# An expert mixture on 8 cores: padding slots skipped by the row gathers, results scattered to rows in order of choice and token

### What is the reference?

```python
def hierarchical_moe(h, w_group_router, ..., w_gate_up, w_down):
    t = h.reshape(B * S, D)
    g_p, g_idx = lax.top_k(group_probs, 1)                        # one group of 4
    top_vals, top_idx = lax.top_k(sel_logits, TOP_K_INNER)        # two of its 8 experts
    top_w = jax.nn.softmax(top_vals, axis=-1) * g_p
    ...
    for g in range(N_EXPERT_GROUPS):
        gu = jnp.einsum('td,edf->tef', t, w_gate_up[g])
        gate, up = jnp.split(gu, 2, axis=-1)
        act = jax.nn.silu(gate) * up * combine[:, g, :, None]
        y = y + jnp.einsum('tef,efd->td', act, w_down[g])

for i in range(DEPTH):                                            # DEPTH = 2
    y = sliding_window_sink_attention(...) if i == 0 else chunked_spatial_gating(...)
    x = layer_norm(DEEPNORM_ALPHA * x + (1 + gt_m) * y, ...)
    y = hierarchical_moe(x * (1 + sc_f) + sh_f, ...)
    x = layer_norm(DEEPNORM_ALPHA * x + (1 + gt_f) * y, ...)
```

### Which lines change?

The table entries of padding become 65536, and the gathers get a bound: an index above it moves no row. A real entry is now `choice * 2048 + token`; for the gathers VectorE makes a second copy of the table with the choice taken out. The store of a whole buffer by SP becomes two indirect scatters by POOL, of 128 slots each, bounded in the same way, to row `choice * 2048 + token` of `ys`. The reading back, by POOL's indirect gathers before, becomes plain loads of 128 rows by SP, in the spatial gating and in the tail. Each layer has a table of its own. Where a row is left out, the row buffer keeps what it held; some of the buffers are zeroed once before a layer's experts. At the end of the diff stand POOL's gathers of the spatial gating, SP's store, and SP's loads of the spatial gating and of the tail.

```diff
+PAD = 65536
-    tokid_d = din("tokid", [128, NT], I32)
+    tokid_d = din("tokid", [128, 2 * NT], I32)
-    ys_d = nc.dram_tensor("ys", [8192, D], F32, kind="Internal").ap()
+    ys_d = nc.dram_tensor("ys", [2 * NT * 128, D], F32, kind="Internal").ap()
...
-            tell(dve.memset(slots[:], 0), dve_init, "pads")
+            tell(dve.memset(slots[:], PAD), dve_init, "pads")
...
                     if e >= 3:
-                        dve.wait_ge(*st_ys[e % 3].at(l, e - 3))
+                        dve.wait_ge(*st_ys[e % 3].at(l, e - 3, 1))
...
+                dve.wait_ge(*ld_slots.at(l))
+                link(dve.tensor_scalar(out=sgx[0][:, 0:64], in0=slots[:, 0:64], scalar1=float(NT * 128), scalar2=-float(NT * 128),
+                                       op0=ALU.is_ge, op1=ALU.mult))
+                dve.tensor_tensor(out=slots[:, 64:128], in0=sgx[0][:, 0:64], in1=slots[:, 0:64],
+                                  op=ALU.add).then_inc(*dve_rows.next(l, "slots"))
...
                         pool.indirect_dma_start(
                             out=hrow[e % 4][:, j, :], out_offset=None, in_=xh_d,
-                            in_offset=bass.IndirectOffsetOnAxis(ap=slots[:, 2 * e + j:2 * e + j + 1], axis=0)
+                            in_offset=bass.IndirectOffsetOnAxis(ap=slots[:, 64 + 2 * e + j:65 + 2 * e + j], axis=0),
+                            bounds_check=last_row, oob_is_err=False
                         ).then_inc(*ld_row[e % 4].next(l, e, j))
+                def give(e):
+                    s = e % 3
+                    for j in range(2):
+                        pool.wait_ge(*dve_y.at(l, e, j, 1))
+                        pool.indirect_dma_start(
+                            out=ys_d, out_offset=bass.IndirectOffsetOnAxis(ap=slots[:, 2 * e + j:2 * e + j + 1], axis=0),
+                            in_=ysb[s][:, j, :], in_offset=None, bounds_check=last_result, oob_is_err=False
+                        ).then_inc(*st_ys[s].next(l, e, j))
...
                         load_expert(l, e + 3)
+                    if e >= 1:
+                        give(e - 1)
                     hook(e)
...
-                    for k in range(2):
...
-                        pool.indirect_dma_start(
-                            out=gbuf[q % 3], out_offset=None, in_=ys_d,
-                            in_offset=bass.IndirectOffsetOnAxis(ap=idx[:, 2 * NT + c:2 * NT + c + 1], axis=0)
-                        ).then_inc(*ld_gb.next(u, k))
...
-                        sp.wait_ge(*dve_y.at(l, e - 1, 1, 1))
-                        s = (e - 1) % 3
-                        sp.dma_start(out=ys_d[(e - 1) * 256:e * 256, :].rearrange("(j p) d -> p j d", p=128),
-                                     in_=ysb[s]).then_inc(*st_ys[s].next(l, e - 1))
...
+                    for k in range(2):
+                        q = 2 * u + k
+                        if q >= 3:
+                            sp.wait_ge(*dve_comb.at(*divmod(q - 3, 2)))
+                        sp.dma_start(out=gbuf[q % 3], in_=ys_d[(k * NT + u) * 128:(k * NT + u + 1) * 128, :]
+                                     ).then_inc(*ld_gb.next(u, k))
...
+            def fetch(t):
+                for k in range(2):
+                    sp.dma_start(out=gtail[t % 6][:, k, :], in_=ys_d[(k * NT + t) * 128:(k * NT + t + 1) * 128, :]
+                                 ).then_inc(*ld_tail[t % 5].next(t, k))
```

More of the change, by code:

```diff
@@ L111, in make @@
     xd_d = nc.dram_tensor("xd", [NT * 128, D], F32, kind="Internal").ap()
-    tab_d = nc.dram_tensor("tab", [8192 + 4096, 1], I32, kind="Internal").ap()
+    tab_d = [nc.dram_tensor(f"tab{l}", [8192 + 4096, 1], I32, kind="Internal").ap() for l in range(2)]
     mod_d = nc.dram_tensor("mod", [4, D], F32, kind="Internal").ap()
     wb_d = nc.dram_tensor("wb", [2, NE, 128, 6144], BF16, kind="Internal").ap()
-    ys_d = nc.dram_tensor("ys", [8192, D], F32, kind="Internal").ap()
+    ys_d = nc.dram_tensor("ys", [2 * NT * 128, D], F32, kind="Internal").ap()
     out_d = nc.dram_tensor("out", [NT * 128, D], F32, kind="ExternalOutput").ap()
@@ L150, in make @@
         cact_rep = sb("cact_rep", [128, 8, 128], BF16)
-        ctmp = sb("ctmp", [128, 8])
         xnbf = sb("xnb", [128, 2 * D], BF16)
@@ L203, in make @@
         wsel = sb("wsel", [128, 2, NT])
-        idx = sb("idx", [128, 4 * NT], I32)
+        idx = sb("idx", [128, 2 * NT], I32)
         rb = sb("rb", [128, 32])
@@ L210, in make @@
         onesm = sb("onesm", [128, 128], BF16)
-        slots = sb("slots", [128, 96], I32)
-        tokid = sb("tokid", [128, NT], I32)
+        slots = sb("slots", [128, 128], I32)
+        tokid = sb("tokid", [128, 2 * NT], I32)
         hTr = [xnb[i].rearrange("p (k c) -> p k c", k=8) for i in range(2)]
@@ L241, in make @@
         Vaug = [sb(f"Vaug{i}", [128, 4, 65], BF16) for i in range(3)]
-        dent = sb("dent", [128, 16])
+        dent = R[:, 2544:2560]
+        ctmp = R[:, 2528:2536]
         place[0] = es
@@ L360, in make @@
         ld_gb = dsig("ld_gb", 3)
-        ld_tail = [dsig(f"ld_tail{s}") for s in range(6)]
+        ld_tail = [dsig(f"ld_tail{s}") for s in range(5)]
         st_out = dsig("st_out")
@@ L372, in make @@
         dve_route, dve_affine, dve_hTe, dve_act, dve_y = sig("dve_route"), sig("dve_affine"), sig("dve_hTe"), sig("dve_act"), sig("dve_y")
+        dve_rows = sig("dve_rows")
         dve_gprep, dve_comb, dve_v, dve_gated, dve_last = sig("dve_gprep"), sig("dve_comb"), sig("dve_v"), sig("dve_gated"), sig("dve_last")
@@ L494, in dense_dve @@
             dve.memset(A1[:], 1.0)
-            dve.memset(A0[:], 0.0)
+            dve.memset(A0[:], 0.0).then_inc(*dn_dve[l].next("zero"))
             link(dve.tensor_tensor(out=dcomb, in0=wraw, in1=wsel[:], op=ALU.subtract))
@@ L568, in dense_sp @@
                     sp.dma_start(out=xd_d[t * 128:(t + 1) * 128, :], in_=x[:, t, :]).then_inc(*dn_st[l].next(t))
+            sp.wait_ge(*dn_dve[l].at("zero"))
+            if l == 1:
+                sp.wait_ge(*dn_st[l].at(NT - 1))
+            for i in range(2 * NT):
+                sp.dma_start(out=ys_d[i * 128:(i + 1) * 128, :], in_=A0[:]).then_inc(*dn_st[l].next("zero", i))
             yield
@@ L1099, in act_program @@
             act.wait_ge(*ld_c.at())
-            act.activation(out=ctmp[:], in_=ctmp[:], func=AF.Silu).then_inc(*act_misc.next("silu"))
+            act.activation(out=ctmp, in_=ctmp, func=AF.Silu).then_inc(*act_misc.next("silu"))
             act.wait_ge(*dve_init.at("sin"))
@@ L1230, in act_program @@
                 if t == 0:
-                    act.wait_ge(*st_ys[0].at(1, 30))
-                    act.wait_ge(*st_ys[1].at(1, 31))
+                    act.wait_ge(*st_ys[0].at(1, 30, 1))
+                    act.wait_ge(*st_ys[1].at(1, 31, 1))
                 link(act.activation(out=junk[0], in_=x[:, t, :], func=AF.Identity, scale=-1.0 / D, accum_out=mvt[:, t, 0:1]))
@@ L1453, in route_c @@
                 tr = trash[:, :, ts]
-                ix = idx[:].rearrange("p (s k t) -> p s k t", s=2, k=2)
+                ix = idx[:].rearrange("p (k t) -> p k t", k=2)
                 dve.wait_ge(*pe_route.at("cnt", l, g))
@@ L1472, in route_c @@
                 link(dve.tensor_tensor(out=hi_, in0=hi_, in1=v12[:, :, ts], op=ALU.mult))
-                tell(dve.tensor_tensor(out=ix[:, 0, :, ts], in0=hi_, in1=tr, op=ALU.add), dve_route, l, g, "idx")
+                tell(dve.tensor_tensor(out=ix[:, :, ts], in0=hi_, in1=tr, op=ALU.add), dve_route, l, g, "idx")
                 if g == NG - 1:
@@ L1477, in route_c @@
                          dve_route, l, g, "flag")
-                link(dve.tensor_tensor(out=eb_, in0=eb_, in1=rk_, op=ALU.add))
-                tell(dve.tensor_tensor(out=ix[:, 1, :, ts], in0=eb_, in1=v12[:, :, ts], op=ALU.mult), dve_route, l, g, "back")
             def route(l, t):
@@ L1511, in dve_program @@
             dve.wait_ge(*act_misc.at("silu"))
-            dve.tensor_copy(out=cact_rep[:], in_=ctmp[:].unsqueeze(2).to_broadcast([128, 8, 128])).then_inc(*dve_init.next("cact"))
+            dve.tensor_copy(out=cact_rep[:], in_=ctmp.unsqueeze(2).to_broadcast([128, 8, 128])).then_inc(*dve_init.next("cact"))
             dve.memset(bqkv[:], 0.0)
@@ L1615, in down @@
                                               ).then_inc(*dve_y.next(l, e, j, nb))
+                dve.wait_ge(*dve_route.at("wsel", l, NG - 1))
+                ins = dve.memset(hrow[3], 0.0)
+                if l == 1:
+                    dve.memset(hrow[0], 0.0)
+                    ins = dve.memset(hrow[1], 0.0)
+                ins.then_inc(*dve_rows.next(l, "hrow"))
+                dve.wait_ge(*ld_slots.at(l))
[3 more added lines that the diff above has]
+                                  op=ALU.add).then_inc(*dve_rows.next(l, "slots"))
                 T(0, 0)
@@ L1755, in dve_program @@
                 if t < NT:
-                    dve.wait_ge(*ld_tail[t % 6].at(t, 1))
+                    dve.wait_ge(*ld_tail[t % 5].at(t, 1))
```

(50 more changed lines are left out.)

### What does the profiler show before the change?

How to read it: one execution, slowest core, us unless ns; L and a number is a source line. 1 busy time by engine, 2 the same in 40 slices (tenths; PEclk the granted TensorE clock), 3 DMA queues, 4 the chain that set the end, 5 groups by cost and what they waited for, 6 DMA issues and landing times.

```text
span 2343.7 us, 31163 instructions; the slowest of 8 cores (2306.2 to 2343.7 us)
## 1 busy us (share of the span) xinstructions
PE 1316.3 (56%) x9655; PEld 809.3 (35%) x9655; DVE 1218.4 (52%) x2531; ACT 645.4 (28%) x1255; POOL 458.2 (20%) x578
## 2 busy tenths in 40 slices
PE   1588777861344445352327988788861736656500
PEld 0344454540233333232213444444430524434400
DVE  2455666663244443351317667577654526555368
ACT  1344454430111111010113433443331311112123
POOL 2121020212211111010102221313111311111067
PEclk9788888885677777576758999999995877777755
DMA  9989878799899999999872889888978799999977
GB/s 149 191 149 99 111 100 122 100 100 121 92 198 230 225 217 220 195 209 192 249 148 63 151 147 138 146 145 135 131 106 229 168 247 249 248 242 260 259 241 239
DMA packets 91386, 407.96 MB, mean 174 GB/s; under 512 B 20261, under 2 KB 20261, under 8 KB 79525
## 3 DMA queue, kind: packets, MB, share of 16 engines
q0 software_dynamic: 41584, 211.43, 61.8%
q1 hardware_dynamic: 49626, 194.34, 25.6%
HBM read 449.24 MB, written 160.53 MB: 260 GB/s over the span
## 4 chain that ended last, share of the span: by engine, by line
DMA 37%; PE 22%; DVE 20%; issue 8%; another core or an unknown queue 5%; POOL 4%; ACT 3%; DVEq 1%; SPq 1%; POOLq 0%; ACTq 0%
DMA sb_W<-wb 7%; DMA sb_x<-xd 6%; PE bank L871 6%; DMA sb_W<-ys,sb_idx 3%; DMA xh<-sb_xnb 3%; PE bank L723 3%; DMA ys<-sb_hT 2%; PE bank L885 2%; DMA sb_A<-adaP 2%; DMA sb_hT<-xd 2%; DMA sb_Z<-gmlp_b_out 2%; DMA xd<-sb_hT 2%; PE bank L974 2%; PE bank L627 2%
## 5 line engine op out<-in xcount | busy, mean ns | idle before, releaser
L871 PE MATMUL bank<-sb_hT,sb_W 128*128 128x256 bf16 x1984 | 308.2, 323 | 240.1 <-DMA sb_W<-wb 188.8
L871 PEld LDWEIGHTS bank<-sb_hT,sb_W 128*128 128x128 bf16 x1984 | 222.7, 115 | 295.5 <-issue 243.8
L1593 DVE TENSOR_SCALAR sb_hT<-bank,sb_H 128x256 bf16<-128x256 f32 x256 | 127.1, 538 | 221.0 <-PE bank L853 214.4
L1158 ACT ACTIVATE sb_hT<-bank,sb_H 128x256 bf16<-128x256 f32 x256 | 130.4, 562 | 388.1 <-PE bank L853 388.1
L974 PE MATMUL bank<-sb_W,sb_Z 128*128 128x512 bf16 x512 | 138.9, 420 | 16.3 <-ACT sb_Z L1195 16.3
L1613 DVE TENSOR_TENSOR sb_hT<-bank,sb_gtbf 128x512 f32<-128x512 f32 x176 | 109.5, 682 | 70.6 <-DMA ys<-sb_hT 69.3
L1168 ACT ACTIVATE sb_R<-bank 128x512 f32<-128x512 f32 x64 | 38.2, 597 | 361.7 <-PE bank L871 361.7
L926 PE MATMUL bank<-sb_x,sb_Z 128*128 128x512 bf16 x512 | 129.7, 399 | 8.1 <-DVE sb_cact_rep L1684 5.3
L885 PE MATMUL bank<-sb_W,sb_R 128*128 128x512 bf16 x496 | 130.1, 408 | 0.0
L1088 ACT ACTIVATE sb_xnb<-sb_hT,sb_nmr,sb_rstdt 128x1024 bf16<-128x1024 f32 x32 | 39.7, 1240 | 326.2 <-DVE sb_nmr L1373 286.9
L1902 POOL DMA_INDIRECT sb_hT<-xh,sb_slots x64 | 60.8, 950 | 310.0 <-PE bank L853 251.1
(11 more groups left out here) (268 smaller groups left out, 2727.1 us busy)
## 6 DMA issues: line engine op xcount, KB each, us to landing
wb<-moe_w POOLq DMA_DIRECT2D x38, 1536.0 KB, 22.6
sb_W<-wb SPq DMA_DIRECT2D x36, 1536.0 KB, 32.5
ys<-sb_hT SPq DMA_DIRECT2D x44, 1024.0 KB, 32.6
sb_W<-moe_w POOLq DMA_DIRECT2D x26, 1536.0 KB, 25.4
ys<-sb_Z SPq DMA_DIRECT2D x20, 1024.0 KB, 31.3
sb_A<-adaP POOLq DMA_DIRECT2D x30, 512.0 KB, 11.8
sb_x<-xin SPq DMA_DIRECT2D x16, 512.0 KB, 9.8
xd<-sb_x SPq DMA_DIRECT2D x16, 512.0 KB, 44.5
```

The lines of the kernel that those rows point to most:

```text
L871: ins = pe.matmul(banks[b][:, f * 256:(f + 1) * 256], wgu[:, k, fc:fc + 128], hTe[i][:, k, :], start=(k == 0), stop=(k == 7))
L1158: ins = act.activation(out=hTe[e % 2][:, k, :], in_=banks[0][:, k2 * 256:(k2 + 1) * 256], func=AF.Identity, scale=H1[haff][:, k:k + 1], bi ...
L1593: ins = dve.tensor_scalar(out=hTe[e % 2][:, k, :], in0=banks[1][:, k2 * 256:(k2 + 1) * 256], scalar1=H1[haff_i][:, k:k + 1], scalar2=H0[ha ...
```

### How fast was the old version?

| | |
|---|---|
| time, median of three runs | 2350.28 us |
| the profiled execution's own time | 2344.72 us |
| its span, slowest core | 2343.7 us (cores: 2306.2 to 2343.7) |
| experts of layer 0, by the chain that ended last | 614 to 1146 us |
| experts of layer 1 | 1818 to 2238 us |
| tail, with no TensorE work | 2238 to 2344 us |
| busy: PE, DVE, ACT, POOL | 56%, 52%, 28%, 20% |
| bytes moved by the 16 DMA engines | 407.96 MB, mean 174 GB/s |
| the chain that ended last | DMA 37%, PE 22%, DVE 20%, issue 8% |
| results' scaling (line 1613) | x176, 109.5 us busy, 70.6 us idle before it, 69.3 of them for the store of `ys` |

### What was predicted before the run?

The prediction took DMA transfers to set the pace in the two expert stages. Savings of 80 + 65 us there and 20 us at the start of the spatial gating, 165 us off 2350, gave 2185 us, range 2100 to 2290.

### Faster or slower?

Run time went down by 10.1%.

The changed kernel takes 2107.26 us (median of four runs, 2105.23 to 2125.01); the kernel before, timed beside it, 2348.87 us. The ratio is 0.8988, 95% interval [0.8939, 0.9038]: about 242 us less. The profiled execution has a span of 2104.2 us.

What follows compares the result with a forecast made beforehand.

Steps and rivals of the forecast that it cites:

- the two expert stages were given 145 us: Expert stages: 80 us saved in the first and 65 us in the second, from fewer gathered rows and stored results.
- The change acts where transfers set the pace.: Expert stages: DMA engines busy 0.96 and 0.93 of the time, TensorE only 249.67 of 532 and 247.40 of 420 us.
- The bytes left out, 25 MB a stage: Expert stages: half the slots left out, about 8.4 MB of gathered rows and 16.8 MB of stored results in each.
- The prediction's upper bound: Expert stages: if time went with bytes, the bytes left out would save 121 and 105 us.
- POOL's queue is dearer: Stores moving from SP's to POOL's queue: 6.9 against 3.1 us per MB, leaving 47 us net saved a stage.
- The 20 us at the start of the spatial gating: Start of spatial gating: first rows, as plain loads on SP's queue, should come about 20 us sooner.
- The tail: Tail after the experts: stays as it is, VectorE busy 81.88 of its 106 us and the same bytes read.
- The way to slower: Expert stages: scatters wait behind 1.5 MB casting loads, VectorE then TensorE lack a buffer; 2400 us, chance of slower 0.10.

### Why the prediction came out as it did

The forecast was 2185 us (range 2100 to 2290), 165 us less; the kernel became 242 us faster, 2107.26 us, in the range and near its fast end. That it lies in the range is luck in part: the two expert stages were given 145 us and gained 254, and the largest piece of the gain had no term in the sum. The main cause of the measured gain was this: before the change every unused slot gathered one and the same row, row 0 of `xh` (in the second expert stage most often, as the code has it), and those slow reads held the DMA engines that all transfers share. With the kernel before changed in this alone, its padding naming rows spread over `xh` and as many bytes, packets and queues as ever, the time fell by 4.7% [4.3, 5.2], about 111 of the 242 us, and TensorE's waits for weights from 239.0 to 135.2 us. The gathers' packets, two rows in each, took 523 and 418 ns on average in the two expert stages before and 218 and 208 ns with the spread rows; SP's packets of the same size took 180 and 178 against 190 and 179 ns. With padding gathered from row 0 put back into the changed kernel it took 2264.12 us, 0.961 of the time before; with the padding of each partition gathered from a row of its own, on the same chip, 2130.14 us, 0.905.

In steps that were each run, in shares of the time before: padding spread over rows, 0.953; padding not gathered at all, 0.941; stores moved from SP to POOL's scatters, with plain reading back, but all 8,192 results still stored, 0.932; only the 4,096 real results stored, 0.899. So of 0.101, 0.047 is the repeated row, 0.033 the halved stores, 0.012 the gathers' bytes, and 0.010 the move of queue with the reading back, the last not clear of its uncertainty. The kernels down to 0.932 ran on one chip; the step to 0.899 is one between chips, and takes it that such ratios carry over.

Point by point:

- "The change acts where transfers set the pace." Right. The gain lies in the expert stages, 155 and 99 us to VectorE's last scaling of results, and TensorE's and VectorE's busy times there moved little (TensorE's from 250 to 248 and from 247 to 236 us, VectorE's by 1 us at most). TensorE's waits for weights fell from 239.0 to 54.3 us.
- The bytes left out, 25 MB a stage, were right: 50.2 MB in all. Their worth was not. The prediction's upper bound took the stage's mean rate (121 and 105 us), but that rate was itself lowered by the repeated row: 208 GB/s in the first stage, 247 with the rows spread. Measured alone, 16.7 MB of gathers from spread rows cost about 22 us (in the changed kernel, not clear of its uncertainty) to 27 us (in the one before) of the kernel's time, and 33.5 MB of stored padding about 77 us. That the upper bound's 226 us look much like the measured 254 us of both stages is chance.
- "POOL's queue is dearer", 6.9 us per MB against 3.1, was the step that failed. It divided each queue's busy share by its bytes and took the quotient for a price. With the same 67 MB of results stored and the same gathers skipped, the kernel that scatters through POOL had expert stages of 754 us together to VectorE's last scaling and 788 us to the landing of the last results, the one that stores through SP 773 and 784 us. By the prices the move would have cost about 250 us. POOL's share held the casting loads and the slow reads of row 0; spreading those rows lowered it by 167 us of all 16 engines at the same packets and bytes.
- The 20 us at the start of the spatial gating, from plain loads in place of gathers, came and were spent again. From the landing of the last results to the first matmul it was 75 us before and 60 us after, and the first two tiles took 20.70 and 30.59 us in place of 14.04 and 46.10. But the last scatter took 19.88 us to land, the last store 5.63 us; the prediction had no term for it. From VectorE's last scaling to that matmul it was 81 us before and 82 us after.
- The tail was right: 106 to 100 us, with VectorE busy for 81 us in both.
- The way to slower, scatters that wait behind casting loads until VectorE lacks a buffer, did not occur: VectorE's idle time before the scaling into two of the three buffers fell from 70.6 to 14.9 us.

Not settled: where the repeated reads queue up. The traces show longer packets and a lower rate, not the place. How many different rows are needed between one and 128 was not tried, nor whether it is the repeats within one gather that count.

### What carries over to other kernels?

Ask what padding indices point at. A default of zero turns every padding slot of a gather into a read of the same row, and a row for each partition is almost as good as skipping (0.905 against 0.899 of the time before). And a queue's busy share divided by its bytes is not the price of moving a transfer onto it: the same bytes cost more while something else makes packets slow; put a suspected cost back alone, at the same bytes, before a sum is built on it.

### What did the runs show of the hardware?

- Reads of one row of 2 KB, some 4,096 in a stage, are slow and hold the DMA engines. In the changed kernel with padding gathered again, the engines were busy 0.96 of the first stage at 195 GB/s with one row, 0.94 at 238 GB/s with spread rows, at the same bytes of the whole span. In the kernel before, the gathers' packets took 523 and 418 ns on average in the two stages, and 218 and 208 ns with spread rows; over some 4,096 padding rows a stage that is an estimate of 0.2 to 0.3 us more of one engine for each. Over all of POOL's packets the time of 16 engines differs by 167 us there, and by 215 us in the changed kernel. The shares are of single profiles: with 128 rows POOL's share was 58.7%, with 2,048 it was 56.5%, at ratios whose intervals overlap.
- The Trainium skill, DMA: Bandwidth & Descriptors, "Latency and other measured facts", has copies slowed by row pitches of large powers of two, with a cause in HBM that it calls an inference; no run here shows whether the repeated row has the same cause.
- A skipped row of a scatter is still a packet. Of the changed kernel with all 8,192 results of a layer scattered, the trace has 92,555 packets, 25,511 of them under 512 B. With the real results alone it has as many, and those under 512 B are more:

```profile
DMA packets 92555, 357.76 MB, mean 170 GB/s; under 512 B 33700, under 2 KB 33700, under 8 KB 80693
```

  That is 8,189 more for 8,192 skipped results. For 8,192 skipped rows of the gathers, whose packets hold two rows, it is 4,079 more (29,621 in the changed kernel with padding gathered again, 33,700 without). POOL's time to issue one gather was 945 ns before, 997 ns with the bound alone, 1,017 ns in the changed kernel.
- The HBM row on the profile's page did not see the change: 449.24 MB read and 160.53 MB written before, 449.25 and 160.58 after, while the DMA queues moved 50.2 MB less.
